# Weight sums of the seven-product sets: added by accumulating transfers on GpSimd's queue instead of by VectorE

## The chip, the cores and the metric

The kernel runs on one core of one Trainium2 chip. The metric is the device time of one execution in microseconds, as the median of several runs. Engines: PE (TensorE), DVE (VectorE), ACT (ScalarE), POOL (GpSimd) and SP (SyncE), which here only issues transfers.

## The reference, cut to what matters

Two transformer blocks in float32 on 512 tokens of width 1024. The first block has two layers (a gated linear attention with sparse attention, then a spatial gating unit), the second has one layer with two attentions. Each of the three layers ends in a squared-ReLU network of hidden width 4096, and only these three networks (called ffn0, ffn1 and ffn2 in the kernel) are touched here:

```python
def _squared_relu_mlp(x, w1, w2):
    h = jax.nn.relu(x @ w1)
    return (h * h) @ w2
# second block: u = jnp.square(jax.nn.relu(h @ w_ff1[l] + b_ff1[l])); ffn_out = u @ w_ff2[l] + b_ff2[l]
```

## The kernel before

Weights come as panels of 128 x 1024 float32 (512 KB) from one array `stream` in HBM; 374 of them are multiplied. Each float32 value is split in two parts, hi (rounded) and lo (the rest), and each product is made as hi·hi + hi·lo + lo·hi. So each panel passes these stations:

- SP loads it into `raw[:, slot, 1]` (line 1623). There are six slots; a load waits until the product that used the slot last is done (`BEFORE`, `TURN`). In steady work the load of a panel goes out five turns of PE before the panel's own turn.
- ACT copies it rounded into `ring[:, slot, 0]` (the hi part, `act_split`, line 451).
- DVE writes `raw - hi` into `ring[:, slot, 1]` (the lo part, `dve_split`, line 476). That is the same memory as `raw[:, slot, 1]`, so the panel is gone after it.
- PE waits for `lo_done` and runs 24 pairs of weight load and matmul.

The hidden width is cut into four groups. Group 0 is computed panel by panel. In groups 1 to 3 the first layer is computed in two sets of seven products (a Strassen-like scheme: seven products of half-size blocks in place of eight). We call them set A (u = 0) and set B (u = 1); after them come eight panels of the second layer (four and a tail in group 3). There are 3 networks x 3 groups = 9 A sets and 9 B sets. All of this is one order written out by hand for each engine.

A set's seven panels land in positions 0 to 6, as the tiles "11", "22", "11", "12", "11", "12", "22" (`SET_LANDS`). Four of them are not used as they land, but as sums:

- position 1 gets tile "21" added to it;
- position 2 gets the finished position 1 added;
- position 3 gets the finished position 2 added;
- position 4 gets tile "21" added.

PE takes the positions in the order 0, 1, 2, 4, 3, 5, 6 (`SET_TURN`). We count turns 0 to 6 of each set.

Before the change SP loads tile "21" once for each set into a tile `other` (line 1630), and DVE makes the four sums (`dve_add_tile`, line 463), each one just before the lo part of the position ahead of it. A sum reads the earlier position's `raw`, so the lo part of position 1 is written only after the sum of position 2, and that of position 2 only after the sum of position 3 (`dve_split` waits for `summed(m + 1)`). ACT waits for a position's own sum before its hi part. In a set, ACT and DVE split the position two ahead of the turn (`ffn_splits`).

DVE also carries the combinations of the seven results (`dve_set_sums`, `dve_set_22`, `dve_set_12`, `dve_set_21`, lines 1098 to 1121), the lo parts of the hidden values (`dve_quad_lo`, line 1095), and in the second layer the adds to `acc` (line 1256), all in one queue in program order. POOL does nothing during the sets.

Of the kernel before, what the change touches and what calls it, by code (L numbers as in the profile page):

```python
# [24 lines left out]
ALU = mybir.AluOpType  # L25
AX = mybir.AxisListType

P = 128
# [4 lines left out]
KC = D // P  # L33
FF = 4 * D
RING = 4
# [16 lines left out]
GROUPS = FF // D  # L52
# [32 lines left out]

SET_LANDS = ("11", "22", "11", "12", "11", "12", "22")
SET_ADDS = (None, "21", 1, 2, "21", None, None)
SET_SUM = (None, 1, 2, 3, 4, None, None)
SET_TURN = (0, 1, 2, 4, 3, 5, 6)
TILE = ("11", "12", "21", "22")  # L90
SET_BANK = (0, 2, 1, 3, 1, 0, 3)
# [2 lines left out]
def set_of(n):  # L94

    for f, name in enumerate(FFNS):
        i = n - BASE[name]
        if 2 * KC <= i < FFN_N:
            g, j = place_in_ffn(i)
            if j < 2 * SEVEN:  # L100
                return 2 * (GROUPS - 1) * f + 2 * (g - 1) + j // SEVEN, j % SEVEN
    return None
# [192 lines left out]
def build(nc, stream, x, vec, con, rope, cmp_pos, cmp_w1, cmp_w2, gate_w, w_s, b_s, rpb, mask, out, stop=None):  # L295
    with ExitStack() as ctx:
        sems = {}

        def sem(name):
            if name not in sems:  # L300
                sems[name] = ctx.enter_context(nc.semaphore(name))
            return sems[name]
# [38 lines left out]
        def at(name, shape, kb, dt=F32):  # L341
            assert shared + int(kb * 1024) + int(np.prod(shape[1:])) * 4 <= nc.sbuf_usable_end, name
            return nc.alloc_sbuf_tensor_at(name, shape, dt, offset=shared + int(kb * 1024))
# [6 lines left out]
        lneps = at("lneps", [P, T], 56)  # L350
        gained = at("gained", [P, T], 58)
        quads = at("quads", [P, 4, T], 48)
        other = at("other", [P, 2, KC * P], 72)
        n1, n1f = (nc.alloc_sbuf_tensor_at(name, [P, 4, 2, HT], dt, offset=xf_at) for name, dt in (("n1", F32R), ("n1f", F32)))
        n2, n2f = (at(name, [P, 4, 2, HT], 56, dt) for name, dt in (("n2", F32R), ("n2f", F32)))
        n3, n3f = (at(name, [P, 4, 2, HT], 64, dt) for name, dt in (("n3", F32R), ("n3f", F32)))
# [77 lines left out]
        def summed(m):  # L434

            at = set_of(m)
            if at is None or SET_SUM[at[1]] is None:
                return None
            return 4 * at[0] + SET_SUM[at[1]]

        def act_split(act, n):

            m = n + AHEAD
            if m >= NP:
                return
            at_slot = SLOT[m]
            if summed(m) is not None:
                act.wait_ge(sem("set_sums"), summed(m))
            else:
                act.wait_ge(landed[m % RING], 16 * (m // RING + 1))  # L450
            nc.scalar.activation(ring[:, at_slot, 0], raw[:, at_slot, 1], ACT.Copy).then_inc(hi_done, 1)  # L451

        def dve_add_tile(dve, n):

            d, i = set_of(n)
            dve.wait_ge(landed[n % RING], 16 * (n // RING + 1))
            if SET_ADDS[i] == "21":
                dve.wait_ge(sem(f"other_in{d % 2}"), 16 * (d // 2 + 1))
                more = other[:, d % 2]
            else:  # L460
                dve.wait_ge(sem("set_sums"), summed(n - i + SET_ADDS[i]))
                more = raw[:, SLOT[n - i + SET_ADDS[i]], 1]
            nc.vector.tensor_tensor(raw[:, SLOT[n], 1], raw[:, SLOT[n], 1], more, ALU.add).then_inc(sem("set_sums"), 1)  # L463

        def dve_split(dve, n):
            m = n + AHEAD
            if m >= NP:
                return
            at_slot = SLOT[m]
            if m + 1 < NP and summed(m + 1) is not None:  # L470
                dve_add_tile(dve, m + 1)
            dve.wait_ge(hi_done, m + 1)
            at = set_of(m)
            if at is not None and at[1] in SET_ADDS:
                dve.wait_ge(sem("set_sums"), summed(m + 1))
            nc.vector.tensor_tensor(ring[:, at_slot, 1], raw[:, at_slot, 1], ring[:, at_slot, 0].bitcast(F32),  # L476
                                    ALU.subtract).then_inc(lo_done, 1)

# [70 lines left out]
        def pool_squares(pool, i):  # L549

            for k in range(1, KC):
                pool.wait_ge(sem("sq_ready"), 8 * i + k + 1)
                pool.wait_ge(sem("sq_summed"), 8 * i + (k if k > 1 else 0))
                nc.gpsimd.tensor_tensor(part[:, :], sq[:, 0] if k == 1 else part[:, :], sq[:, k % 2], ALU.add)\
                    .then_inc(sem("sq_summed"), 2 if k == 1 else 1)
# [113 lines left out]
        def pool_post_full(pool, r, following=lambda k: None):  # L669

            pool.wait_ge(sem("base_ready"), 1 if r == 1 else 2)
            for k in range(4):
                pool.wait_ge(sem("post_sq"), 8 * r + k + 1)
                if k > 0:
                    pool.wait_ge(sem("post_part"), POST_PART[r] + k)
                nc.gpsimd.tensor_tensor(part[:, :], part[:, :], xf[:, k], ALU.add).then_inc(sem("post_part"), 1)  # L676
                following(k)
# [207 lines left out]
        def pool_gain_part(pool, k):  # L885

            pool.wait_ge(*acc_final(0, k))
            gain = col("norm_g", 7 * KC + k).to_broadcast([P, T])
            if k == 0:
                pool.wait_ge(sem("base_mean"), 1)  # L890
                nc.gpsimd.tensor_tensor(spare[:, :], acc[:, 0], gain, ALU.mult).then_inc(sem("gain_part"), 1)
                return
            pool.wait_ge(sem("gain_part"), 2 * k - 1)
            nc.gpsimd.tensor_tensor(gained[:, :], acc[:, k], gain, ALU.mult).then_inc(sem("gain_part"), 1)
            pool.wait_ge(sem("gain_part"), 2 * k)
            nc.gpsimd.tensor_tensor(spare[:, :], spare[:, :], gained[:, :], ALU.add).then_inc(sem("gain_part"), 1)
# [221 lines left out]
        def dve_set_21(dve, s, g, u):  # L1118
            first, d = set_at(s, g, u)
            dve.wait_ge(panel_done, first + 7)  # L1120
            nc.vector.tensor_tensor(quads[:, 0], ps[4 * u + 3][:, :], quads[:, 0], ALU.subtract).then_inc(sem("set_sum"), 1)

        GAINS = {"ffn0": 2, "ffn1": 6}

        def gain_of(s, k):
# [481 lines left out]
        @block.sync  # L1607
        def _(sp):
            sp.dma_start(vecs[:, :], vec).then_inc(sem("vecs_in"), 16)
            sp.dma_start(raw[:, 0, 1, 0:T], stream[0][:, 0:T]).then_inc(sem("first_in"), 16)  # L1610
            sp.dma_start(h[:, 0], x[:, 0]).then_inc(sem("x_in0"), 16)
            sp.dma_start(raw[:, 0, 1, T:2 * T], stream[0][:, T:2 * T]).then_inc(landed[0], 16)
            for k in range(1, KC):
                if k % 2 == 0:
                    sp.dma_start(raw[:, k // 2, 1], stream[k // 2]).then_inc(landed[k // 2], 16)
                sp.dma_start(h[:, k], x[:, k]).then_inc(sem(f"x_in{k}"), 16)
            sp.dma_start(cons[:, :], con).then_inc(sem("cons_in"), 16)

            for n in range(RING, NP):
                if BEFORE[n] is not None:  # L1620
                    sp.wait_ge(panel_done, TURN[BEFORE[n]] + 1)
                sp.wait_ge(landed[n % RING], 16 * (n // RING))
                sp.dma_start(raw[:, SLOT[n], 1], stream[SRC[n]]).then_inc(landed[n % RING], 16)
                at = set_of(n)
                if at is not None and at[1] == 0:
                    d = at[0]
                    if d >= 2:
                        sp.wait_ge(sem("set_sums"), 4 * (d - 1))
                        sp.wait_ge(sem(f"other_in{d % 2}"), 16 * (d // 2))
                    sp.dma_start(other[:, d % 2], stream[SET_SRC[d] + TILE.index("21")]).then_inc(sem(f"other_in{d % 2}"), 16)  # L1630
            for k in range(KC):
                sp.wait_ge(sem("y_ready"), k + 1)
                sp.dma_start(out[:, k, half(0)], h[:, k, half(0)]).then_inc(sem("stored"), 16)
            for k in range(0, KC - 2, 2):
                sp.wait_ge(sem("y_ready"), KC + k + 2)
                sp.dma_start(out[:, k:k + 2, half(1)], h[:, k:k + 2, half(1)]).then_inc(sem("stored"), 16)
            for k in range(KC - 2, KC):
                sp.wait_ge(sem("y_ready"), KC + k + 1)
                sp.dma_start(out[:, k, half(1)], h[:, k, half(1)]).then_inc(sem("stored"), 16)
            sp.wait_ge(sem("stored"), 16 * (KC + KC // 2 + 1))  # L1640

        @block.gpsimd
        def _(pool):
# [36 lines left out]
            for s in range(2):  # L1680
                for q in range(3):
                    for c in range(2):
# [3 lines left out]
                        if 2 * q + c > 1:  # L1686
                            pool.wait_ge(sem("post_part"), 5 * s + 2 * q + c - 1)
                        nc.gpsimd.tensor_tensor(part[:, half(s)], xf[:, 0, 0:HT] if 2 * q + c == 1 else part[:, half(s)],
                                                xf[:, q, half(c)], ALU.add).then_inc(sem("post_part"), 1)
            pool_squares(pool, 1)  # L1690
            pool_post_full(pool, 1)
            for s in range(2):
                for q in range(3):
# [25 lines left out]
                    .then_inc(sem("post_part"), 1)  # L1719
            pool_base_sum(pool)  # L1720
            pool_squares(pool, 2)
            pool_post_full(pool, 3, lambda k: pool_gain_part(pool, k))
            for q in range(3):
                pool_post_half(pool, 3, 0, q)
# [30 lines left out]
                            pool_ln_lo(pool, m, s, k)  # L1755

            pool_ln(1, "mix2_out", h, True)
            pool_ln(2, "ffn2", acc, False)

        @block.tensor  # L1760
# [1629 lines left out]
```

## Time and profile before

| | us |
|---|---|
| median of 3 runs | 2011.74 (2011.65 to 2012.68) |
| profiled execution, its time | 2011.64 |
| its span in the trace | 2009.9 |
| PE busy | 1988.7 (99%) |
| DVE busy | 1244.9 (62%) |
| ACT busy | 930.5 (46%) |
| POOL busy | 175.8 (9%) |

The span is what the trace covers; the execution's own time is 1.7 us more. Busy times of the engines overlap. A busy PE share of 99% says that nothing else holds the kernel for long.

### The profile page before, as it was taken

What the parts mean: (1) busy time and instruction counts of PE and PEld (TensorE: products, weight loads), DVE (VectorE), ACT (ScalarE), POOL (GpSimd) and SP (SyncE); (2) the same over time, 40 slices, a digit from 0 to 9 for tenths busy, and PEclk for the clock granted to TensorE, in tenths of its full rate; (3) what the DMA queues carried; (4) which work ended last, traced back from release to release, by engine and by line L of the source; (5) the groups of instructions that cost most, each with busy time, mean ns of one, the idle gap of its engine ahead of it and who ended that gap; (6) DMA issues with size and microseconds to landing.
All of it is one profiled execution on the core that took longest, in us unless ns stands there. A gap on an engine that the chain in (4) does not pass through costs nothing.

```text
span 2009.9 us, 30736 instructions
## 1 busy us (share of the span) xinstructions
PE 1988.7 (99%) x12508; PEld 1745.1 (87%) x12508; DVE 1244.9 (62%) x1928; ACT 930.5 (46%) x1546; POOL 175.8 (9%) x162
## 2 busy tenths in 40 slices
PE   9999999999999999999999999999999999999998
PEld 7888898889898888889798999987888898989897
DVE  6557767766476646537874666738544545757474
ACT  7425655444363533323552535535554436445262
POOL 1001011000001002212200003300000210000000
PEclk9999999999999999999999999999999999999999
DMA  5222012444352322222253443232112213445341
GB/s 196 80 76 72 23 54 95 147 147 167 116 179 74 126 95 84 84 94 89 102 177 116 168 147 126 98 105 93 53 64 84 95 53 111 157 136 173 120 163 42
DMA packets 62396, 220.26 MB, mean 110 GB/s; under 512 B 6976, under 2 KB 9168, under 8 KB 62256
## 3 DMA queue, kind: packets, MB, share of 16 engines
q1 hardware_dynamic: 60432, 210.98, 30.6%
q0 software_dynamic: 1824, 7.32, 1.0%
q8 instruction: 99, 1.62, 0.3%
q14 instruction: 41, 0.34, 0.1%
HBM read 216.18 MB, written 2.10 MB: 109 GB/s over the span
## 4 chain that ended last, share of the span: by engine, by line
PE 91%; DVE 5%; ACT 2%; issue 1%; DMA 0%; POOL 0%; SPq 0%; ACTq 0%; DVEq 0%
PE ps L503 40%; PE ps L1009 18%; PE ps L1413 5%; PE ps L584 4%; PE ps L2083 3%; PE ps L2160 3%; PE ps L623 3%; PE ps L1353 2%; PE ps L1396 2%; PE ps L1370 1%; PE ps L2173 1%; PE ps L1782 1%; PE ps L938 1%; DVE ring L476 1%; PE ps L1919 1%; PE ps L2071 1%
## 5 line engine op out<-in xcount | busy, mean ns | idle before, releaser
L476 DVE TENSOR_TENSOR ring<-raw,ring 128x1024 fp32r<-128x1024 f32 x374 | 473.1, 1271 | 175.8 <-ACT ring L451 171.0
L451 ACT ACTIVATE ring<-raw 128x1024 fp32r<-128x1024 f32 x374 | 388.2, 1051 | 321.1 <-DVE raw L463 187.0
L503 PE MATMUL ps<-xb,ring 128*128 128x512 f32 x2208 | 504.8, 390 | 1.7 <-DVE xb L1242 1.7
L503 PEld LDWEIGHTS ps<-xb,ring 128*128 128x128 f32 x2208 | 414.0, 188 | 88.8 <-DVE xb L1242 2.1
L503 PE MATMUL ps<-xa,ring 128*128 128x512 f32 x1320 | 308.3, 392 | 0.2 <-DVE ring L476 0.2
L503 PEld LDWEIGHTS ps<-xa,ring 128*128 128x128 f32 x1320 | 246.1, 188 | 51.7 <-issue 1.3
L1009 PE MATMUL ps<-xa,ring 128*128 128x256 f32 x1728 | 211.7, 283 | 0.0
L1009 PEld LDWEIGHTS ps<-xa,ring 128*128 128x128 f32 x1728 | 209.9, 192 | 0.7
L1009 PE MATMUL ps<-n,ring 128*128 128x256 f32 x1296 | 160.6, 284 | 0.3
L1009 PEld LDWEIGHTS ps<-n,ring 128*128 128x128 f32 x1296 | 157.3, 192 | 2.0 <-DVE ring L476 1.2
L1256 DVE TENSOR_TENSOR acc<-acc,ps 128x512 f32<-128x512 f32 x68 | 46.8, 688 | 177.3 <-PE ps L503 177.3
L1413 PE MATMUL ps<-xa,ring 128*128 128x512 f32 x432 | 104.3, 396 | 0.0
L623 PE MATMUL ps<-xa,ring 128*128 128x256 f32 x768 | 97.1, 286 | 1.7 <-ACT xa L752 0.8
L623 PEld LDWEIGHTS ps<-xa,ring 128*128 128x128 f32 x768 | 93.6, 192 | 5.1 <-ACT xa L959 1.8
L1413 PEld LDWEIGHTS ps<-xa,ring 128*128 128x128 f32 x432 | 79.5, 188 | 18.1
L584 PE MATMUL ps<-xb,ring 128*128 128x256 f32 x576 | 71.6, 285 | 0.0
L584 PEld LDWEIGHTS ps<-xb,ring 128*128 128x128 f32 x576 | 70.3, 192 | 0.5
L2083 PE MATMUL ps<-ring,xa 128*128 128x512 f32 x288 | 65.7, 390 | 0.0
L2083 PEld LDWEIGHTS ps<-ring,xa 128*128 128x128 f32 x288 | 54.0, 188 | 11.1
L2160 PE MATMUL ps<-yhi,ring 128*128 128x512 f32 x192 | 59.3, 390 | 0.0
L676 POOL TENSOR_TENSOR part<-part,xf 128x512 f32<-128x512 f32 x8 | 12.2, 1529 | 504.9 <-ACT xf L660 504.9
L1451 ACT ACTIVATE n_p<-ps,stat 128x128 f32<-128x128 f32 (+3 forms) x64 | 32.9, 524 | 43.7 <-DVE stat L1488 43.7
(406 smaller groups left out, 2497.2 us busy)
## 6 DMA issues: line engine op xcount, KB each, us to landing
raw<-in_stream SPq DMA_DIRECT2D x374, 512.0 KB, 3.2
other<-in_stream SPq DMA_DIRECT2D x18, 512.0 KB, 4.5
t<-in_rpb POOLq DMA_DIRECT2D x8, 384.0 KB, 5.1
h<-in_x SPq DMA_DIRECT2D x8, 256.0 KB, 7.2
c_w<-in_cmp_w POOLq DMA_DIRECT2D x4, 512.0 KB, 4.5
out_y<-h SPq DMA_DIRECT2D x10, 128.0 KB, 1.8
out_y<-h SPq DMA_DIRECT2D x3, 256.0 KB, 2.2
cons<-in_con SPq DMA_DIRECT2D x1, 578.0 KB, 9.2
```

Source lines behind the costliest of these rows:

```text
L451: nc.scalar.activation(ring[:, at_slot, 0], raw[:, at_slot, 1], ACT.Copy).then_inc(hi_done, 1)
L476: nc.vector.tensor_tensor(ring[:, at_slot, 1], raw[:, at_slot, 1], ring[:, at_slot, 0].bitcast(F32), ALU.subtract).then_inc(lo_done, 1)
L503: mm = nc.tensor.matmul(bank[:, :], ring[:, SLOT[n], w, k * P:(k + 1) * P], operand[:, k, xx], start=(start and i == 0 and w == 0 and xx = ...
L584: mm = nc.tensor.matmul(ps[bank][:, half(q % 2)], ring[:, SLOT[n], w, k * P:(k + 1) * P], operand[:, k, xx, half(s)], start=(k == 0 and w ...
L623: mm = nc.tensor.matmul(ps[QUAD[c]][:, half(s)], ring[:, SLOT[n0 + k // 2], w, at_w:at_w + P], xa[:, k, xx, half(s)], start=(k == 0 and w ...
L1009: mm = nc.tensor.matmul(bank[:, half(i)], ring[:, SLOT[n], w, at_w:at_w + P], moving[:, k, xx], start=(c < 5 and i == 0 and k == 0 and w = ...
L1256: ins = nc.vector.tensor_tensor(acc[:, k], acc[:, k], src, ALU.add)
L1353: mm = nc.tensor.matmul(ps[4 + g][:, block], q[r, p, t * P:(t + 1) * P], keys, start=True, stop=c not in masks)
L1396: mm = nc.tensor.matmul(ps[2][r, t * P:(t + 1) * P], v, turned[:, i % 2, g, at + j * P:at + (j + 1) * P], start=first, stop=last)
L1413: mm = nc.tensor.matmul(ps[BANK[n]][:, :], ring[:, SLOT[n], w, k * P:(k + 1) * P], operand[:, k, xx], start=(k == 0 and w == 0 and xx == 0 ...
L2083: mm = nc.tensor.matmul(ps[V_BANKS[g][t]][:, :], xa[:, k, xx, t * P:(t + 1) * P], ring[:, SLOT[n], w, (k % 2) * T:(k % 2) * T + T], start= ...
L2160: mm = nc.tensor.matmul(ps[BANK[n]][:, :].rearrange("p (t d) -> p t d", t=TB), ring[:, SLOT[n], w, k * P:(k + 1) * P], y_block(KC * i + k, ...
```

## The change

The tile `other` and its loads go, and so do DVE's four adds in each set. In their place POOL's program gets `pool_pairs(pool, s)`, once for each network. For each set it goes through positions 1 to 4: it waits until the position's panel has landed and, for positions 2 and 3, until the sum before has landed too, and then issues a transfer with `accum_op=ALU.add` into the position. Position 1 and position 4 take tile "21" from HBM; 2 and 3 take the neighbour position from SBUF. At a set's end it waits for the sum of position 3. The sums 1, 2, 3 count on a semaphore `chain_in`, the sum of position 4 on `pair_in`; ACT and DVE wait for these as before for `set_sums`. The rest stays: the slots, the order of turns and the order of splits.

```diff
-SET_SUM = (None, 1, 2, 3, 4, None, None)
+SET_CHAIN = (1, 2, 3)
...
-        other = at("other", [P, 2, KC * P], 72)
...
         def summed(m):
             at = set_of(m)
-            if at is None or SET_SUM[at[1]] is None:
+            if at is None or SET_ADDS[at[1]] is None:
                 return None
-            return 4 * at[0] + SET_SUM[at[1]]
+            if at[1] in SET_CHAIN:
+                return sem("chain_in"), 16 * (len(SET_CHAIN) * at[0] + SET_CHAIN.index(at[1]) + 1)
+            return sem("pair_in"), 16 * (at[0] + 1)
...
-                act.wait_ge(sem("set_sums"), summed(m))
+                act.wait_ge(*summed(m))
...
-        def dve_add_tile(dve, n):
...
-            if m + 1 < NP and summed(m + 1) is not None:
-                dve_add_tile(dve, m + 1)
             dve.wait_ge(hi_done, m + 1)
             at = set_of(m)
             if at is not None and at[1] in SET_ADDS:
-                dve.wait_ge(sem("set_sums"), summed(m + 1))
+                dve.wait_ge(*summed(m + 1))
...
+        def pool_pairs(pool, s):
+            for g in range(1, GROUPS):
+                for u in range(2):
+                    first, d = set_at(s, g, u)
+                    for i in range(1, 5):
+                        n = first + i
+                        pool.wait_ge(landed[n % RING], 16 * (n // RING + 1))
+                        if SET_ADDS[i] == "21":
+                            more = stream[SET_SRC[d] + TILE.index("21")]
+                        else:
+                            pool.wait_ge(*summed(first + SET_ADDS[i]))
+                            more = raw[:, SLOT[first + SET_ADDS[i]], 1]
+                        pool.dma_start(raw[:, SLOT[n], 1], more, accum_op=ALU.add).then_inc(summed(n)[0], 16)
+                    pool.wait_ge(*summed(first + SET_CHAIN[-1]))
...
                 sp.dma_start(raw[:, SLOT[n], 1], stream[SRC[n]]).then_inc(landed[n % RING], 16)
-                at = set_of(n)
-                if at is not None and at[1] == 0:
...
-                    sp.dma_start(other[:, d % 2], stream[SET_SRC[d] + TILE.index("21")]).then_inc(sem(f"other_in{d % 2}"), 16)
...
             pool_squares(pool, 1)
+            pool_pairs(pool, "ffn0")
             pool_post_full(pool, 1)
...
             pool_squares(pool, 2)
+            pool_pairs(pool, "ffn1")
             pool_post_full(pool, 3, lambda k: pool_gain_part(pool, k))
...
             pool_ln(1, "mix2_out", h, True)
+            pool_pairs(pool, "ffn2")
             pool_ln(2, "ffn2", acc, False)
```

## Rows read from the trace of the kernel before

**Rows 1.** The page, first part: busy time (share of the span) and instructions.
```profile
PE 1988.7 (99%) x12508; PEld 1745.1 (87%) x12508; DVE 1244.9 (62%) x1928; ACT 930.5 (46%) x1546; POOL 175.8 (9%) x162
```
**Rows 2.** Busy times of stretches: sets A and B, second layer before them.
```profile
core 0: us, PE busy (x) PEld busy (x) DVE busy (x) ACT busy (x) POOL busy (x), PEclk, DMA share, GB/s
467.30:487.60 20.30, 20.30 (x171) 20.29 (x170) 14.11 (x15) 11.29 (x16) 0.00 (x0) 1.00 0.61 208
487.60:507.90 20.30, 20.30 (x170) 20.10 (x169) 17.18 (x20) 14.23 (x21) 0.00 (x0) 1.00 0.54 182
424.00:467.30 43.30, 43.30 (x192) 35.86 (x191) 20.57 (x22) 11.37 (x13) 0.00 (x0) 1.00 0.31 109
```
**Rows 3.** The waits of 467 to 508 us: who for whom, us, times, longest.
```profile
PEld ps L1009 <- DVE ring L476: 0.2, 1, 0.2
```
**Rows 4.** Groups of instructions: count, busy, mean ns, idle before.
```profile
L476 DVE TENSOR_TENSOR ring<-raw,ring 128x1024 fp32r<-128x1024 f32 x374 | 473.1, 1271 | 175.8 <-ACT ring L451 171.0
L451 ACT ACTIVATE ring<-raw 128x1024 fp32r<-128x1024 f32 x374 | 388.2, 1051 | 321.1 <-DVE raw L463 187.0
...
L463 DVE TENSOR_TENSOR raw<-raw 128x1024 f32<-128x1024 f32 x36 | 43.9, 1220 | 0.0
L463 DVE TENSOR_TENSOR raw<-raw,other 128x1024 f32<-128x1024 f32 x36 | 43.9, 1219 | 0.0
```
**Rows 5.** The timeline of a set pair (start, us, engine, line).
```profile
445.74 22.09 SPq L1623 DMA_DIRECT2D raw<-in_stream  x5
...
467.31 3.04 PE L1009 MATMUL ps<-xa,ring 128*128 128x256 f32 x24
467.50 6.08 SPq L1623 DMA_DIRECT2D raw<-in_stream  x3
...
473.67 0.38 SPq L1630 DMA_DIRECT2D other<-in_stream  x1
...
476.13 32.26 SPq L1623 DMA_DIRECT2D raw<-in_stream  x12
...
490.34 9.06 PE L1009 MATMUL ps<-n,ring 128*128 128x256 f32 x72
...
490.97 1.23 DVE L476 TENSOR_TENSOR ring<-raw,ring 128x1024 fp32r<-128x1024 f32 x1
...
494.98 1.22 DVE L476 TENSOR_TENSOR ring<-raw,ring 128x1024 fp32r<-128x1024 f32 x1
```
**Rows 6.** Transfers by line: count, KB, median us from issue to landing.
```profile
raw<-in_stream SPq DMA_DIRECT2D x374, 512.0 KB, 3.2
other<-in_stream SPq DMA_DIRECT2D x18, 512.0 KB, 4.5
...
wst<-in_w_s POOLq DMA_DIRECT2D x1, 512.0 KB, 4.6
bs<-in_b_s POOLq DMA_DIRECT2D x1, 512.0 KB, 6.1
```
**Rows 7.** Line 1665, POOL's loads of 512 KB: issue in ns, landing in us.
```profile
L1665 POOL DMA_DIRECT2D c_w<-in_cmp_w x4: 537/537/564, 161.9 to 177.1; - x4
DMA to landing us min/median/max: 3.4/4.5/6.2
```
**Rows 8.** Queues in 169.5 to 175 us: one such load alone (packets, MB, share of engines).
```profile
q0 software_dynamic: 144, 0.52, 28.2%
```
**Rows 9.** POOL's timeline: a start after another engine's end.
```profile
1285.43 0.74 POOL L966 TENSOR_TENSOR xa<-h,xa 128x256 fp32r<-128x256 f32 x1 [0.20 <-ACT h L962]
```
**Rows 10.** As rows 2, after PE's last matmul; PEclk is the eighth column.
```profile
2001.00:2002.00 1.00, 0.19 (x1) 0.00 (x0) 0.29 (x1) 0.45 (x1) 0.00 (x0) 1.00 0.00 0
...
2004.00:2005.00 1.00, 0.00 (x0) 0.00 (x0) 1.00 (x3) 0.98 (x3) 0.00 (x0) 1.00 0.00 0
2005.00:2006.00 1.00, 0.00 (x0) 0.00 (x0) 1.00 (x4) 1.00 (x3) 0.00 (x0) 0.50 0.11 38
```

More of the change, by code:

```diff
@@ L451, in act_split @@
             nc.scalar.activation(ring[:, at_slot, 0], raw[:, at_slot, 1], ACT.Copy).then_inc(hi_done, 1)
-        def dve_add_tile(dve, n):
[L455 to L463, printed above, removed]
         def dve_split(dve, n):
@@ L1623, in _ @@
                 sp.dma_start(raw[:, SLOT[n], 1], stream[SRC[n]]).then_inc(landed[n % RING], 16)
-                at = set_of(n)
-                if at is not None and at[1] == 0:
[L1626 to L1629, printed above, removed]
-                    sp.dma_start(other[:, d % 2], stream[SET_SRC[d] + TILE.index("21")]).then_inc(sem(f"other_in{d % 2}"), 16)
             for k in range(KC):
```

## The prediction

> **What bounds the kernel now.** I read the busy shares first: PE is busy for 1988.7 of 2009.9 us [rows 1]. The reader is to see that a change can gain only where PE waits. The table by stretches says where that is: in both sets of a pair PE is busy for all of 20.30 us, at a granted clock of 1.00, and so it is in the second layer before them [rows 2]. The table of waits then gives the one wait of a set pair that names a lo part: PE's weight load waits 0.2 us for DVE [rows 3]. So DVE's adds hardly cost time; they are late by 0.2 us once in a set pair. The timeline of a pair, last, gives the due times that the sums must meet [rows 5].
>
> **What goes.** Four adds a set, 72 in all, of 1.22 us each: 87.8 us of DVE time [rows 4]. All of it lies beside PE. What can come back is the 0.2 us wait, nine times: 1.8 us. The 18 loads of `other` leave SP's queue (0.38 us of issue each) [rows 5], and SP is never late with a panel; worth nothing. They return on POOL's queue as 36 reads of tile "21", with 36 transfers inside SBUF. POOL is idle in both sets [rows 2], and what stands behind its new waits in its program (the adds of squares for the norm behind the network) reads results of the last second-layer panels, so POOL's waiting itself costs nothing. Its issue of 0.54 us [rows 7] is part of the landing times used below.
>
> **What comes: the chain.** The lo part of position 2 may be written only when three transfers have landed one after the other, each issued after the one before. Set B is the tight one. Its turns start at 487.60, 490.34 (position 1), and, with 8.89 us to the next stretch at 499.23 over three turns, 493.3 (position 2) and 496.25 (position 4). The panel of position 1 is issued at 476.13 [rows 5] and lands after 3.2 us [rows 6], at 479.3. Today lo 2 is written from 490.97 to 492.2, 1.1 us early.
>
> Let L be one link: POOL's start after a semaphore, 0.2 us [rows 9], and the accumulating transfer from issue to landing. The third sum lands at 479.3 + 3L, and lo 2 takes 1.3 us more (1.23 us and a start). PE does not wait if 479.3 + 3L + 1.3 is at most 493.3, so L up to 4.2 us, a transfer up to 4.0 us.
>
> **The price of a transfer.** The trace before has no accumulating one. The nearest rows are POOL's plain loads of 512 KB: 3.4 us alone [rows 7], 4.6 us with one behind it, 6.1 us for the one behind [rows 6]. Alone, its packets take 28.2% of 5.5 us, so 1.55 us of the 16 engines' time [rows 8]; the other 1.85 us is fixed. To add, an engine must also fetch the destination. Below: that hides behind the copy, 3.4 us. Above: it counts as two more passes, 3.4 + 3.1 = 6.5 us. I take one more pass: 3.4 + 1.55 = 4.95 us.
>
> The other traffic comes on top. In a set SP issues a 512 KB load about every 2.9 us; `other`, just behind such a load, lands in 4.5 us where a load by itself takes 3.2 [rows 6]: 1.3 us. Below zero here has no reason. The engines had a share of 0.61 in set A [rows 2], which is 12.4 us of 20.3; the four adding transfers of a set at 3.1 us would bring another 12.4 us in place of the 1.5 us of `other`, so a free queue is not to be expected. I take 1.3 us for each link. The pair's transfer (position 4) goes out 0.5 us after the third link and shares the engines with it: 4.6 against 3.4, 1.2 us [rows 6, 7]. So L = 0.2 + 4.95 + 1.3 = 6.45 us.
>
> The Trainium skill (Collectives: The Full Stack, The bandwidth ceiling: the fold count and why AG ≠ RS ≠ AR) says that a reduce in the DMA engines is slower than a copy because the add needs two source reads, and gives 62.28 against 32.35 GB/s. It speaks against this change; by it the second pass is an estimate of 1.5 us and the sum comes out as mine, while without it L would be 4.9 us. No accumulating transfer runs before the change, so no row bears it out yet.
>
> **The sum.** Sum 2 lands at 479.3 + 12.9 = 492.2, lo 1 is done at 493.5, due 490.34: PE waits 3.2 us before turn 1. Sum 3 lands at 479.3 + 19.35 + 1.2 = 499.85, lo 2 is done at 501.2, due 493.3: in all 7.9 us late, so 4.7 us more before turn 2. Position 4 comes next: DVE has lo 2, lo 3, a hidden lo (0.69 us) and lo 4 behind sum 3, 4.4 us, where turn 3 wants it 4.2 us after sum 3 (1.3 and a turn of 2.9). That is within the same sum, 0.2 us. Nine B sets: 9 x 7.9 = 71 us.
>
> Then the clock. PE's last matmul ends at 2001.2 and the granted clock is still 1.00 in the stretch to 2005, then 0.50, the level of 1.2 GHz [rows 10]: it fell after 3.8 us idle. The wait of 4.7 us is longer. A turn wholly at the lower level costs 2.9 us more. Bounds: nothing (the waits stay short, or it comes back at once) and two turns, 5.8 us. I take half a turn, 1.5 us, for 13.5 us in nine sets.
>
> Set A has more room. Position 1 is issued at 445.74 [rows 5] and lands at 448.9; lo 2 is due two turns after 467.31, at 473.1. Three links may be up to (473.1 - 1.3 - 448.9) / 3 = 7.6 us each. At 6.45 it costs nothing. The cover is the panels of the second layer, 5.4 us each in place of 2.9.
>
> The profiled execution took 2011.64 us (span 2009.9 and 1.7 around it), 0.1 under the median of 2011.74, so the sum can be set against either: 2011.6 + 71 + 13.5 = 2096 us.
>
> **The rivals.**
>
> First, the adding transfer is no slower than a plain one and other traffic hardly touches it (the other side). Then L is 3.6 us, the sum 3 lands at 490.1, lo 2 is done at 491.4 and all is hidden; what remains is the 1.8 us gain: 2010 us. It decides at a transfer of 4.0 us. For it: 3.4 us alone [rows 7]. Against: `other` and POOL's pairs took 4.5 to 6.1 us beside other traffic.
>
> Second, the add is free in the engines but traffic is not: L = 0.2 + 3.4 + 1.3 = 4.9 us, 14.7 + 1.2 + 1.3 gives lo 2 at 496.5, 3.2 us late, waits too short to move the clock: 2011.6 + 29 = 2041 us. For it: the engines' data phase is half of the landing time only.
>
> Third, the add costs two passes or more: L = 0.2 + 6.5 + 1.3 = 8.0 us. Lo 2 is done at 479.3 + 24 + 1.2 + 1.3 = 505.8, 12.5 us late; with two turns' worth of the clock at half its cost, 3 us, 15.5 x 9 = 140 us. Set A passes its 7.6 us by 3 x 0.4 + 1.2 = 2.4 us, 22 us more: 2173 us.
>
> Fourth, DVE, ACT and PE gain from the 87.8 us taken off DVE in places that I do not see. Against: outside the sets DVE makes no sums, and inside them PE has no other wait [rows 2, 3]. It would need more than the 1.8 us that are there; little chance.
>
> **How the numbers follow.** A difference under 0.2%, 4 us, can't be told from none. Forecast (one more pass, 2060 to 2130 by the bounds of traffic and clock) 0.43; second rival (2020 to 2060) 0.25; third (2130 to 2200) 0.18; first (2008 to 2015) 0.12; fourth 0.02. The range leaves out the first and the far end of the third: 2020 to 2170. Faster 0.02, within 0.2% 0.11 (the first rival), slower 0.87.
>
> **What would show it.** POOL's line in `pool_pairs`: 72 issues, with a landing near 6.2 us (under 4.0: first rival; 4.7: second; over 7.5: third). The waits: PE, or its weight load, waiting for DVE's L476-type line in each B set, some 3 and 5 us, and DVE or ACT in turn for a transfer into raw; none in A sets. B sets of 28 us instead of 20.3, A sets and second layers unchanged, as are the attention stages. The granted clock under 1.00 in B sets only. If A sets are long as well, or the second layers, the mechanism is another one; if DVE's own rows get longer (1.22 and 1.27 us now), POOL's descriptors disturb it, which I have priced at nothing.

## The result and the profile after

| | before | after |
|---|---|---|
| median, us | 2011.89 (4 runs, 2011.65 to 2012.68) | 2096.32 (4 runs, 2096.18 to 2097.38) |
| span of the profiled execution | 2009.9 | 2094.5 |
| PE busy | 1988.7 (99%) | 2010.8 (96%) |
| DVE busy | 1244.9 | 1162.3 |
| mean granted clock | 0.999 | 0.983 |

The change makes the kernel slower: ratio 1.042, 95% interval 1.0402 to 1.0438. The forecast was 2096 us.

The page of the changed kernel, its busy times, queues and the chain of work that ended last, answers to [rows 1] and [rows 8]:

```profile
PE 2010.8 (96%) x12508; PEld 1763.2 (84%) x12508; DVE 1162.3 (55%) x1856; ACT 931.7 (44%) x1546; POOL 239.6 (11%) x234
...
q1 hardware_dynamic: 57840, 201.54, 28.3%
q0 software_dynamic: 12192, 45.08, 11.2%
...
PE 79%; DMA 11%; DVE 5%; ACT 3%; issue 1%; POOL 0%; SPq 0%; ACTq 0%; POOLq 0%; DVEq 0%
```

DVE has lost 82.6 us of work, and transfers, which were no part of the chain before, are now 11% of it. Where PE waits is in the table of waits (engine, line, for whom: us in total, times, longest):

```profile
PE ps L996 <- DVE ring L463: 62.0, 23, 9.4
```

L996 is the matmul of the sets (L1009 before), L463 is the lo part (L476 before). The 62.0 us and the 22.1 us by which PE's busy time grew make 84.1, nearly the whole difference of the spans (84.6). The stretches of one set pair, as in [rows 2] (set A, set B with its stall, the second layer before them):

```profile
core 0: us, PE busy (x) PEld busy (x) DVE busy (x) ACT busy (x) POOL busy (x), PEclk, DMA share, GB/s
477.60:497.90 20.30, 20.30 (x170) 20.26 (x170) 11.04 (x12) 9.25 (x12) 0.88 (x1) 1.00 0.77 219
497.90:531.20 33.30, 22.01 (x169) 21.43 (x168) 15.80 (x18) 17.40 (x25) 2.66 (x3) 0.85 0.63 167
434.00:477.60 43.60, 43.60 (x195) 36.13 (x194) 15.89 (x18) 10.65 (x12) 3.51 (x4) 1.00 0.48 133
```

Set A and the second layer are as they were; set B takes 33.3 us in place of 20.3, and only there the clock is under 1.00. This pair has the longest stall of the nine. The timeline of the same pair shows the chain. Each row is start and length in us, engine and line; in brackets the idle time before and what ended it:

```profile
477.65 3.04 PE L996 MATMUL ps<-xa,ring 128*128 128x256 f32 x24
...
491.26 0.88 POOL L1123 DMA_DIRECT2D raw<-in_stream  x1 [14.56 <-DMA raw<-in_stream]
...
500.68 0.88 POOL L1123 DMA_DIRECT2D raw<-raw  x1 [8.54 <-DMA raw<-in_stream]
...
508.93 1.23 DVE L463 TENSOR_TENSOR ring<-raw,ring 128x1024 fp32r<-128x1024 f32 x1 [14.15 <-DMA raw<-raw]
509.38 0.88 POOL L1123 DMA_DIRECT2D raw<-raw  x1 [7.83 <-DMA raw<-raw]
509.93 1.24 POOL L1123 DMA_DIRECT2D raw<-in_stream  x1
...
510.21 4.43 PE L996 MATMUL ps<-n,ring 128*128 128x256 f32 x24 [9.37 <-DVE ring L463]
...
514.29 2.36 DVE L463 TENSOR_TENSOR ring<-raw,ring 128x1024 fp32r<-128x1024 f32 x2 [2.33 <-DMA raw<-raw]
515.66 3.10 PE L996 MATMUL ps<-n,ring 128*128 128x256 f32 x24 [1.02 <-DVE ring L463]
...
519.67 3.13 PE L996 MATMUL ps<-n,ring 128*128 128x256 f32 x24 [0.91 <-DVE ring L463]
```

The first sum is issued at 491.26, the second at 500.68 and the third at 509.38: each waits for the one before. DVE stands idle for 14.15 us until the second sum lets it write lo 1. PE starts turn 1 at 510.21 after 9.37 us, turn 2 after 1.02 more, and turn 3 after another 0.91, which is the wait for position 4, whose transfer went out last, at 509.93. The chain that ended last, in the same stretch, parts each link into the landing of a transfer (from its issue, "DMA") and POOL's start behind it ("issue", and the rest of 0.55 us):

```profile
491.26 8.87 DMA raw<-in_stream
...
500.17 0.51 issue
500.68 8.16 DMA raw<-raw
...
509.93 7.34 DMA raw<-in_stream
```

Over the nine B sets, from POOL's issues and PE's starts: set A's start to the first issue 12.84 us; first link 7.25 us (6.01 to 9.42); second 7.71 us (6.27 to 9.07); from the third issue to turn 3, 10.5 us. Together 38.3 us, where turn 3 came after 28.9 before (496.25 against 467.31, the due times of the prediction): 9.4 us a set, 84 us. By themselves the four transfers of a B set land in 6.70, 7.16, 5.01 and 7.36 us (means, positions 1, 2, 3 and 4).

### The profile page after: what moved, and what is told of

It is laid out like the page before. It is cut to its first block, busy times and chain, and to the rows that moved or that the text cites. A ratio compares the mean times of both kernels' runs of the same rounds, so it can differ in the third digit from the quotient of the medians.

```text
span 2094.5 us, 30682 instructions
## 1 busy us (share of the span) xinstructions
PE 2010.8 (96%) x12508; PEld 1763.2 (84%) x12508; DVE 1162.3 (55%) x1856; ACT 931.7 (44%) x1546; POOL 239.6 (11%) x234
## 3 DMA queue, kind: packets, MB, share of 16 engines
q0 software_dynamic: 12192, 45.08, 11.2%
## 4 chain that ended last, share of the span: by engine, by line
PE 79%; DMA 11%; DVE 5%; ACT 3%; issue 1%; POOL 0%; SPq 0%; ACTq 0%; POOLq 0%; DVEq 0%
PE ps L490 38%; PE ps L996 9%; DMA raw<-in_stream 7%; PE ps L1416 5%; PE ps L571 4%; DMA raw<-raw 4%; PE ps L2082 3%; PE ps L2159 3%; PE ps L610 3%; PE ps L1356 2%; DVE ring L463 2%; PE ps L1399 1%; PE ps L1373 1%; PE ps L2172 1%; PE ps L925 1%
## 5 line engine op out<-in xcount | busy, mean ns | idle before, releaser
L463 DVE TENSOR_TENSOR ring<-raw,ring 128x1024 fp32r<-128x1024 f32 x374 | 472.5, 1271 | 390.9 <-ACT ring L452 195.2
L996 PE MATMUL ps<-n,ring 128*128 128x256 f32 x1296 | 181.4, 304 | 62.1 <-DVE ring L463 62.0
L996 PEld LDWEIGHTS ps<-n,ring 128*128 128x128 f32 x1296 | 175.5, 212 | 67.3 <-DVE ring L463 48.1
L996 PE MATMUL ps<-xa,ring 128*128 128x256 f32 x1728 | 211.7, 283 | 0.0
L996 PEld LDWEIGHTS ps<-xa,ring 128*128 128x128 f32 x1728 | 209.8, 192 | 0.7
L1123 POOL DMA_DIRECT2D raw<-in_stream x36 | 34.9, 970 | 482.3 <-DMA raw<-in_stream 467.9
L2082 PEld LDWEIGHTS ps<-ring,xa 128*128 128x128 f32 x288 | 54.0, 188 | 11.2
L1123 POOL DMA_DIRECT2D raw<-raw x36 | 31.5, 876 | 230.1 <-DMA raw<-raw 115.6
```

The costliest lines, as they stand in the source:

```text
L996: mm = nc.tensor.matmul(bank[:, half(i)], ring[:, SLOT[n], w, at_w:at_w + P], moving[:, k, xx], start=(c < 5 and i == 0 and k == 0 and w = ...
L1123: pool.dma_start(raw[:, SLOT[n], 1], more, accum_op=ALU.add).then_inc(summed(n)[0], 16)
L2082: mm = nc.tensor.matmul(ps[V_BANKS[g][t]][:, :], xa[:, k, xx, t * P:(t + 1) * P], ring[:, SLOT[n], w, (k % 2) * T:(k % 2) * T + T], start= ...
```

## The experiments

Each ran beside the kernel before on the same chip; ratios are to that kernel.

**1. Plain copies in place of the adding transfers**

```diff
-pool.dma_start(raw[:, SLOT[n], 1], more, accum_op=ALU.add)
+pool.dma_start(raw[:, SLOT[n], 1], more)
```

> All 72 transfers on GpSimd's queue stay, with the same waits, but as plain copies: the addition is left out, so the weight sums are not formed. My theory: a link of the chain is long because the engines must fetch the destination as well as the source, one more pass of 1.55 us, and because SP's loads share the engines. Without the addition a transfer lands in 4 to 5 us beside the loads (3.4 alone), a link is some 4.9 us, the third sum is 3 us late in each B set: 2025 to 2045 us. Rival, the queue: software-made transfers inside SBUF are slow as such, whatever they do; then the landing stays at 6 us and the time at 2085 to 2100 us.

Measured: 2063.97 us, ratio 1.0252 (1.0232 to 1.0273). Queues and issues of this kernel (packets, MB, share of 16 engines; then count, KB, median us to landing):

```profile
q0 software_dynamic: 12192, 45.08, 6.4%
...
raw<-in_stream POOLq DMA_DIRECT2D x36, 512.0 KB, 3.8
raw<-raw POOLq DMA_DIRECT2D x36, 512.0 KB, 3.9
```

And of the changed kernel:

```profile
raw<-in_stream POOLq DMA_DIRECT2D x36, 512.0 KB, 6.2
raw<-raw POOLq DMA_DIRECT2D x36, 512.0 KB, 5.7
```

The packets and bytes of the queue are the same, its engine time is not. Less the 1.0% that this queue had before, 11.2% of 2094.5 us is 2.98 us for each of the 72 adding transfers, and 6.4% of 2059.8 us is 1.55 us for each plain one: the add is one more pass. The links of B sets shorten from 7.25 and 7.71 to 5.60 and 6.08 us, 1.6 us each. The time is neither theory's: the add explains 32 of the 84 us, and 52 us stay with transfers that add nothing. The queue alone is not it either: in A sets plain transfers land in 3.2 to 3.6 us (means of the four positions), in B's chain in 5.0, 5.5 and 4.7 us. A link is a landing and 0.55 us of start; beside SP's loads the first two landings are 1.6 and 2.1 us longer than the 3.4 us of one alone [rows 7].

**2. Half the bytes**

```diff
-pool.dma_start(raw[:, SLOT[n], 1], more, accum_op=ALU.add)
+pool.dma_start(raw[:, SLOT[n], 1, 0:4 * P], more[:, 0:4 * P], accum_op=ALU.add)
```

> Each accumulating transfer adds only the first 512 of 1024 columns (256 KB); the other half of each sum is left out. Waits, order and counts are the same. My theory: a link is a fixed part of about 2 us and a part by bytes, 5 us or more beside SP's loads. Half the bytes brings a link from some 7.5 us to 4.5 to 5, the stall of a B set from 9.4 to 1 to 3 us: 2020 to 2040 us. Rival: what costs is the fixed part of three transfers in a row (issue, descriptors, the semaphore); then the time stays above 2070 us.

Measured: 2061.74 us, ratio 1.0241 (1.0221 to 1.0262), between the two. Both links are 5.83 us. Half the bytes of an adding transfer cost the same as all bytes of a plain one, in the queue's engine time too (1.67 and 1.55 us). That speaks for passes over bytes as what a link is priced by, on top of a part that does not shrink; how large that part is beside other traffic, this run does not show.

**3. Keeping the clock up**

```diff
+if u == 1 and c == 1:
+    pe_hold(pe, bank[:, half(0)], 12)
 pe.wait_ge(lo_done, n + 1)
```

> The changed kernel with 12 short matmuls (0.43 us each, 5.2 us) ahead of turn 1 of each B set, into a bank that the turn overwrites, so that PE does not idle long and the granted clock stays at 1.00. Two theories. First: the clock's fall costs what PE's busy time grew by, 22 us of the 84 (my prediction had 13.5 us for it as a term of its own); then this kernel takes 2074 to 2082 us. Second: the chain ends later than the slow turn; turn 2 or turn 3 waits for a transfer anyway, so the slow turn is hidden behind the third link and the pair's transfer; then it takes 2092 to 2098 us, with turn 1 at 2.9 us and longer waits before turns 2 and 3.

Measured: 2099.94 us, ratio 1.0431 (1.041 to 1.0452): the second theory's side, 2 us above its range. PE's timeline in the same set of this kernel (L998 is the set's matmul, L582 the filling ones):

```profile
502.58 5.34 PE L582 MATMUL ps<-cons 128*128 128x256 f32 x24
509.45 3.13 PE L998 MATMUL ps<-n,ring 128*128 128x256 f32 x24 [1.52 <-DVE ring L463]
514.87 7.49 PE L998 MATMUL ps<-n,ring 128*128 128x256 f32 x48 [2.29 <-DVE ring L463]
```

Turn 1 takes 3.13 us in place of 4.43, and turn 2 begins 5.4 us after turn 1 all the same (5.45 before): the wait ahead of it is 2.29 us in place of 1.02. What the faster turn gives, the third link takes. The 12 filling matmuls stand in the row as 24 and take 5.34 us, 48.1 us in nine sets. PE's busy time is 2045.9 us, 1997.8 without them, so about 13 of the 22 us at the low clock are gone, and no time came back: turn 2 waits in all nine sets (0.85 to 2.39 us), and from the third issue to turn 3 it takes 10.5 us as before. The 3.6 us by which this kernel is the slower are those of its chains, whose first issue and first two links come to 0.45 us a set more (13.14, 7.32 and 7.79 us). The other 9 us at the low clock are not removed (turns 2 and 3 here take 7.49 us, so the clock fell later); what such a late fall costs is told below, under the clock.

**4. Set A by transfers, set B by VectorE**

```diff
+ON_POOL = {(0, 1), (0, 2), (0, 3), (0, 4)}     # (set A, position): on GpSimd's queue
+if ... and (set_of(m + 1)[0] % 2, set_of(m + 1)[1]) not in ON_POOL:
+    dve_add_tile(dve, m + 1)
```

> Set A's four sums by transfers on GpSimd's queue as in the changed kernel, set B's four by VectorE from the tile other as in the kernel before. My theory: the whole price is paid in B sets, because only there the chain begins less than 16 us before its due time; set A's chain is hidden behind 5.4 us panels: 2010 to 2014 us. Rival: the transfers disturb whatever runs beside them (SP's loads of set B land late, set A's fourth transfer is still under way then), worth 0.5 to 1 us in each pair: 2016 to 2021 us.

Measured: 2012.51 us against 2012.82, ratio 1.0 (0.999 to 1.0009). Its table of waits, 467 to 510 us, again has one row for PE, 0.2 us of its weight load for a lo part, as in [rows 3]. Half of the transfers, 36 of them with nine chains of three, cost nothing that can be told from noise (2 us either way).

**5. Two loads held back**

```diff
+if set_of(n) is not None and set_of(n)[0] % 2 and set_of(n)[1] == 5:
+    sp.wait_ge(*summed(n - 2))
 sp.dma_start(raw[:, SLOT[n], 1], stream[SRC[n]]).then_inc(landed[n % RING], 16)
```

> The changed kernel, but SP holds back the loads of set B's positions 5 and 6 (and what follows them) until the third sum has landed. They now fall into the second link. My theory: the engines' time is shared, an adding transfer (two passes, 3.0 us of all engines) takes 7.7 us as second link because two plain loads (1.5 us each) run beside it. Without them it takes about 5, each B set gains 2 to 2.6 us, and the loads are still in time for turns 5 and 6: 2070 to 2080 us. Rival: the link is long by itself (reads and writes of SBUF by GpSimd's queue), the loads beside it don't matter: 2094 us or more.

Measured: 2076.68 us, ratio 1.0311 (1.0264 to 1.0359), 20 us less than the changed kernel, as the first theory has it; its two runs lie 6.9 us apart. POOL's issues of one B set in this kernel:

```profile
489.23 0.88 POOL L1123 DMA_DIRECT2D raw<-in_stream  x1 [13.49 <-DMA raw<-in_stream]
...
495.62 0.88 POOL L1123 DMA_DIRECT2D raw<-raw  x1 [5.51 <-DMA raw<-in_stream]
501.88 0.88 POOL L1123 DMA_DIRECT2D raw<-raw  x1 [5.38 <-DMA raw<-raw]
```

Over nine sets the second link, the one freed of loads, has 5.75 us in place of 7.71, the first 6.96 in place of 7.25. Two loads of 512 KB beside a link are worth 2 us. The changed kernel has the same comparison within itself: its third transfer, during which SP issues no load in seven of nine sets, lands there in 4.8 us, although the pair's transfer runs beside it; the first two, each with three or four loads beside it for a part of its time, take 6.70 and 7.16.

**6. Position 4 before position 3**

```diff
-for i in range(1, 5):
+for i in (1, 2, 4, 3):
```

> GpSimd's program takes the positions in the order 1, 2, 4, 3: the transfer of position 4 goes out during the second link, and the third link is alone. Now the wait ahead of turn 3 is for position 4, issued last. Theory of shared engines: the pair's two passes only move into the second link, which becomes 2 to 3 us longer, while the third becomes 2 us shorter; turn 2 then sets the end: 2090 to 2112 us. Rival, the order is the fault: the pair is hidden in the second link and each B set gains 1 to 2 us: 2078 to 2088 us.

Measured: 2163.13 us, ratio 1.0741 (1.0683 to 1.0798). Neither theory: I had looked at set B alone. Set A of this kernel:

```profile
473.96 0.88 POOL L1123 DMA_DIRECT2D raw<-raw  x1 [6.49 <-DMA raw<-in_stream]
...
482.64 0.88 POOL L1123 DMA_DIRECT2D raw<-in_stream  x1 [7.80 <-DMA raw<-in_stream]
483.19 1.23 POOL L1123 DMA_DIRECT2D raw<-raw  x1
...
484.42 3.04 PE L996 MATMUL ps<-xa,ring 128*128 128x256 f32 x24
...
494.46 8.47 PE L996 MATMUL ps<-n,ring 128*128 128x256 f32 x48 [4.13 <-DVE ring L463]
```

In set A the panel of position 4 lands last. POOL waits for it (to 482.64) while the second sum is there (position 2's hi part began at 480.20), and the third link goes out behind it, with the pair's transfer beside it, and takes 9.8 us. The third sum is then late, and set A stalls as well, here 4.13 us ahead of turn 2. Which of two transfers stands first in GpSimd's program cost more than anything else that I tried.

**7. Depth one**

```diff
+ON_POOL = {(0, 1), (1, 1), (0, 4), (1, 4)}     # positions 2 and 3 are added by VectorE
```

> Depth one: only the two sums with tile 21 (positions 1 and 4) are made by transfers, in all sets; positions 2 and 3 are added by VectorE as before. My theory: one link ends 20.1 us after set A's start, the two adds by VectorE follow in 1.22 us each, and turn 1 (23.0 us) and turn 2 are nearly in time; position 4, landed, added by a transfer of 6.5 to 7.3 us, split, is 1 to 2 us late for turn 3: 2018 to 2030 us, so most of the 84 us is the depth of the chain. Rival: the price is by number of transfers, half of them half of the price: about 2050 us.

Measured: 2048.12 us, ratio 1.017 (1.0098 to 1.0242): 18 us above my range and where the rival had it, though the two runs lie 11.5 us apart. The two transfers of a B set in this kernel, and PE's turns:

```profile
484.91 0.87 POOL L1152 DMA_DIRECT2D raw<-in_stream  x1 [14.43 <-DMA raw<-in_stream]
...
493.81 1.23 DVE L477 TENSOR_TENSOR raw<-raw 128x1024 f32<-128x1024 f32 x1 [5.37 <-DMA raw<-in_stream]
495.23 0.88 POOL L1152 DMA_DIRECT2D raw<-in_stream  x1 [9.46 <-DMA raw<-in_stream]
...
496.42 7.66 PE L1023 MATMUL ps<-n,ring 128*128 128x256 f32 x48 [1.91 <-DVE ring L490]
```

The one link takes 8.9 us here, the longest of the nine (transfers of 5.6 to 8.8 us, 7.2 in the mean). And position 4 is issued only at 495.23, because its panel, loaded by SP at 488.8, lands after 6.2 us. Over the nine B sets this panel takes 5.1 us here and 3.4 in the kernel before: the adding transfers slow the plain loads too. I had priced the disturbance one way only. The rival's price by count is not borne out by that: in experiment 4 the same number of transfers costs nothing. What counts is how many stand in B sets, in time with its loads.

**8. Set B by transfers, set A by VectorE**

```diff
+ON_POOL = {(1, 1), (1, 2), (1, 3), (1, 4)}
```

> The complement of the run with set A by transfers: set A's sums by VectorE, set B's by transfers. My theory: all of the price is here; set A's fourth transfer no longer disturbs the landing of set B's position 1 (12.8 us after set A's start now, 12.2 without it): 2086 to 2096 us. Rival: the two sets' prices add up from both; then it is well under, 2050 to 2080 us.

Measured: 2090.27 us, ratio 1.0379 (1.0346 to 1.0411), as expected. With experiment 4 it puts 77 of the 84 us on set B alone. Of the other 7, the chains of B sets account for some 3.6: set A's start to the first issue, the first and the second link are 12.75, 7.01 and 7.64 us here, 0.4 us less in all, in nine sets. The expected 0.6 us of earlier landing is 0.1 us. The rest stays open; the two runs of this kernel lie 3.5 us apart.

**9. Position 4 by VectorE**

```diff
+ON_POOL = {(0, 1), (0, 2), (0, 3), (1, 1), (1, 2), (1, 3)}
```

> The chain of positions 1, 2, 3 stays on GpSimd's queue; position 4 is added by VectorE from the tile other (loaded by SP once for each set). My theory: the third link is alone with SP's loads, some 5 us instead of 7.3 with the pair beside it, but position 4 now stands in VectorE's program between the lo parts of positions 2 and 3, after the third sum: turn 3 is due 5.6 us after the third sum, against 9.65 us after the issue of the third link and the pair now. 5.2 + 5.6 = 10.8 against 10.2 us: 2094 to 2104 us. Rival: the pair's two passes are what makes the links long; then each B set gains 1 to 2 us: 2078 to 2088 us.

Measured: 2086.42 us, ratio 1.0367 (1.0348 to 1.0386): 8 us below my range, in the rival's. One B set of this kernel:

```profile
488.86 0.88 POOL L1152 DMA_DIRECT2D raw<-in_stream  x1 [15.80 <-DMA raw<-in_stream]
...
494.85 0.87 POOL L1152 DMA_DIRECT2D raw<-raw  x1 [5.12 <-DMA raw<-in_stream]
...
501.16 0.87 POOL L1152 DMA_DIRECT2D raw<-raw  x1 [5.44 <-DMA raw<-raw]
...
511.64 3.14 PE L1023 MATMUL ps<-n,ring 128*128 128x256 f32 x24 [0.81 <-DVE ring L490]
```

From the third issue to turn 3 it takes 10.5 us here and 10.3 in the mean, where I expected 10.8; it was 10.5 before. The third transfer lands in 4.8 us, but it took only 5.0 with the pair beside it: the 7.3 us of my expectation was the pair's own. The gain is in the first two links, 6.91 and 6.86 us over nine sets in place of 7.25 and 7.71: 1.2 us a set, 11 us. Why they shorten is not settled: the pair's transfer of the same set goes out behind them, and that of set A has landed before the first. My part of the sum was half a microsecond too long, the result was the rival's, and its reason is not shown.

**10. No sums at all**

```diff
 def summed(m):
+    return None
...
-pool_pairs(pool, "ffn0")       (and "ffn1", "ffn2")
```

> No sums at all: neither VectorE's adds nor transfers, and no tile 21 is read; the four positions are multiplied as they land (the additions are left out). It bounds what any way of making the sums could gain over the kernel before. My theory: 87.8 us less of VectorE's time give back only the 0.2 us wait once in a set pair, 1.8 us: ratio to the kernel before 0.9985 to 1.0. Rival: VectorE's adds cost PE time in ways that the table of waits does not show; then 4 us or more are gained, ratio under 0.998.

Measured: 2008.98 us (11 runs) against 2012.45 (15 runs), ratio 0.9983 (0.9974 to 0.9992). The ratio lies between my range and the rival's. The interval (1.6 to 5.2 us) holds my 1.8 us at its lower end; in the traces a B set is 20.32 us long here and 20.57 to 20.64 before, 2.5 us in nine sets. More than the interval's upper end no way of making the sums could gain.

## Why the prediction was right, point by point

**What bounds it.** Right. Experiment 10 shows that VectorE's 87.8 us were beside PE, all but some 2.5 us (I had 1.8); what was there to gain is 0.1 to 0.3%.

**Where the price falls.** Right: B sets (experiments 4 and 8); of the A sets of the changed kernel two are longer, by 0.7 and 0.2 us. The chain of three stands in the timeline above as the prediction has it.

**One more pass.** Right: 2.98 us of all engines for an adding transfer, 1.55 for a plain one, a ratio of 1.92. The rule cited from the Trainium skill (Collectives: The Full Stack, The bandwidth ceiling: the fold count and why AG ≠ RS ≠ AR), that the add needs a second source read, now has a trace that agrees: its own two rates, of collectives, stand 1.93 apart. Alone, the transfer was put at 4.95 us; the shortest landing in the changed kernel is 4.6, and 4.8 is that of the third link in seven of nine sets.

**POOL's start.** This term was mis-sized: 0.2 us in the sum, taken from an add on POOL [rows 9]. In B sets POOL's next issue comes 0.55 us behind a landing (0.63 in the mean behind the panel of position 1). Once behind the panel and once in each of two links, that is 1.1 us a set more than I had, 10 of the 84 us by this estimate.

**Traffic beside it.** The sign was right, the size too small for the first two links: 1.3 us each in the sum, and 1.8 and 2.2 measured (landings of 6.70 and 7.16 us less the 4.95 of one alone); with plain copies, 1.6 and 2.1 (experiment 1). For the third link it was too large, as SP's loads have mostly gone by then. With the start, links of 7.25 and 7.71 us stand against 6.45, so two of them are 2.1 us longer. The first issue comes 0.6 us later than taken; 0.4 of it is POOL's start, and the panel itself lands 12.2 us after set A's start where I had 12.0 and the kernel before has 12.5. That the disturbance also goes the other way is seen on later panels: that of position 3 in B sets lands in 6.0 us in the mean, 3.5 before. That transfers issued from SP and from GpSimd run on the same DMA engines and interleave is what the Trainium skill says (DMA: Bandwidth & Descriptors, Issuing engines are not separate DMA queues); experiment 5, 2 us for two loads moved, agrees.

**The last part.** From the third issue to turn 3 I had 11.7 us without the clock (a link of 6.45 without its 0.2 us start, 1.2 for the pair, 1.3 for lo 2 and a turn of 2.9), and 10.5 was measured: the third transfer takes 5.0 us in place of 7.45. Turn 3, not turn 2, sets the end in seven of nine sets: it waits for position 4's transfer, 0.55 us behind the third link, then its hi and lo part, 9.65 us.

**The clock.** This step failed, in two ways. First, when it falls: I had 3.8 us of idle time from [rows 10]. Here PE is idle from 500.84, and the granted clock, the last but two of the numbers in a row, is at the lower level (0.50, 1.2 GHz) from 502.9:

```profile
502.00:503.00 1.00, 0.00 (x0) 0.00 (x0) 0.00 (x0) 0.88 (x2) 0.00 (x0) 0.96 0.80 164
503.00:504.00 1.00, 0.00 (x0) 0.00 (x0) 0.00 (x0) 0.00 (x0) 0.00 (x0) 0.50 0.85 238
```

It falls ten times in the nine B sets, after 2.0 to 4.8 us of idle time, nine times under 3.8. PE's busy time grew by 22 us, more than the 13.5 I took. Second, what that costs: it is hardly a term of the sum. In seven sets turn 3 waits for position 4 whatever the turns before it took. In the other two, turn 2 is the slow one and turn 3 follows it at once, as here (the two turns stand in the last row, 7.33 us):

```profile
1073.80 3.14 PE L996 MATMUL ps<-n,ring 128*128 128x256 f32 x24 [2.71 <-DVE ring L463]
...
1080.13 7.33 PE L996 MATMUL ps<-n,ring 128*128 128x256 f32 x48 [3.19 <-DVE ring L463]
```

There turn 3 begins 3.2 and 3.5 us after position 4's transfer has landed, and 2.4 to 2.5 us in the seven others, so the low clock costs some 2 us of the 84, an estimate; experiment 3, which took 13 of the 22 us away and gained nothing, agrees. Two errors cancel: 13.5 us stood here for what costs 2, and without them the sum falls 13.5 us short, by the first issue and the links less the last part (0.6 + 2.1 - 1.2 = 1.5 us, nine times; the clock's 2 us lie within the last part). That the median came out within 1 us of the forecast is luck in that measure; the mechanism alone gave 2083.

**The shape.** The waits were forecast as 3 us before turn 1 and 5 before turn 2. They are 2.7 to 9.4 before turn 1, and in seven of nine sets under 1.2 before turn 2: the first two links took more, and the third took less and ran beside a turn that was slow.

**The rivals.** The first (2010 us) needed a link under 4.2 us and fell with the first rows. The second (free add, 2041 us) fell with experiment 1 twice over: the add is not free, and without it the time is 2064. The third (two more passes) is refuted by the engines' time, one more pass, and by A sets that do not stall; its link of 8.0 us is near the 7.71 of the second link, but by start and traffic. Against the fourth stands experiment 10: with the 87.8 us gone and nothing in their place, 5.2 us are gained at most.

## What to carry to other kernels

An engine's busy time that lies beside the bound engine is worth nothing when freed; what replaces it must be held against due times, link by link. A chain of dependent transfers has a price of its own, here 7.3 and 7.7 us a link for 512 KB beside other loads and 5.4 with hardly any, that an add of 1.2 us on an idle-enough engine does not have, and it is free only where its first link can start three links early (set A). And time lost to a low clock counts only where the slow work is on the path.

## What was not expected of the hardware

- POOL's issue of an adding transfer takes 0.88 us, 1.24 when it follows another at once, and that of a plain one 0.54.
- A plain 512 KB load by SP beside adding transfers (position 3 of B sets) landed in 6.0 us in the mean, where the kernel before has 3.5.
- Between a landing in the chain and POOL's next issue lie 0.55 us, where a start of POOL's add behind ACT took 0.20.
- Half the bytes with an add cost the engines what all bytes cost without (1.67 and 1.55 us), and gave the same time (2062 and 2064 us).
